# The opening of a 12-section transformer kernel: input and first weights at the head of the queues, the other constants later

## What was changed

x is loaded in two halves, first on SyncE's queue, with the weight tiles behind it. ScalarE's queue begins with the identity and with the first norm's gain, loaded as columns straight from HBM (1,024 single elements). Both halves of x are turned and scaled ahead of the first tile's split. The other constants are issued by ScalarE after it has split the first four tiles; their transposes stand in TensorE's program between tiles 2 and 3, and the copies, the angles and lambda follow on VectorE and ScalarE within the second and third group.

```diff
+        first_g = sb("first_g", [P, KC])
...
+        def norm_gain(sec, c):
+            return first_g[:, c:c + 1] if sec.index == 0 else gain(*norm_of(sec), c)
... SyncE
-            for dst, src, s in (*row_loads[6:], (lam_rows...), (sub_g...)):
-                sp.dma_start(dst, src).then_inc(s, 16)
-            sp.dma_start(x[:], a["x"][0].rearrange("(t p) n -> p t n", p=P)).then_inc(x_in, 16)
+            for t in range(NT):
+                sp.dma_start(x[:, t, :], a["x"][0, t * P:(t + 1) * P, :]).then_inc(x_in[t], 16)
... TensorE, first_group
-                            if t == 0 and h == 1 and kl == 2 and not slow_feed(prev, sec):
+                            if t == 0 and h == 1 and kl == 2 and prev is not None and not slow_feed(prev, sec):
                                 feed_x(prev, sec, 1)
... TensorE, attn
+                def turn_rows():
+                    pe.wait_ge(rows_in, 16 * len(row_loads))
+                    for c in range(KC):
+                        n = ROWS_AT[c]
+                        ins = pe.transpose(ps[:, 6 + c // 4, (c % 4) * P:(c % 4) * P + n], rows[0:n, c * P:(c + 1) * P], ident[0:n, 0:n])
+                    ins.then_inc(rowsT, 1)
                     wide(sec, 2 * p, 512, 0, 2 * (p % 2))
+                    if sec.index == 0 and p == 1:
+                        turn_rows()
                     if p == 2:
                         latents()
                     wide(sec, 2 * p + 1, 512, 1, 2 * (p % 2))
... TensorE, start (the transposes of the rows ahead of feed_x are gone)
-            pe.wait_ge(x_in, 16)
-            feed_x(None, sections[0], 0)
+            for t in range(NT):
+                pe.wait_ge(x_in[t], 16)
+                feed_x(None, sections[0], t)
... ScalarE, begin, after both feed_x
                 if prev is not None:
                     prepare(sec, -1)
                     prepare(sec, 0)
+                else:
+                    for c in range(-AHEAD, 1):
+                        prepare(sec, c)
+                    load_constants()
... ScalarE, attn
-                if sec.index == 0:
-                    for c in range(1 - AHEAD, 1):
-                        prepare(sec, c)
                 begin(prev, sec)
-                if sec.index == 0:
-                    angles()
                 act.wait_ge(rstd_ready.sem, rstd_ready.at(sec, 2))
...
                     if p == 2:
+                        act.wait_ge(gains_ready, 1)
...
                     prepare(sec, 2 * p + 1)
+                    if p == 1 and sec.index == 0:
+                        angles()
... ScalarE, start (load_constants issues all other constants)
-            prepare(sections[0], -AHEAD)
-            act.wait_ge(x_in, 16)
-            act.wait_ge(gains_ready, 1)
+            act.dma_start(ident[:], a["c_ident"]).then_inc(ident_in, 16)
+            with nc.allow_non_contiguous_dma(reason="one gain per input column"):
+                act.dma_start(first_g[:], a["ln1_g"][0].rearrange("(c p) -> p c", p=P)).then_inc(first_g_in, 16)
+            act.wait_ge(first_g_in, 16)
... VectorE, attn (columns, angles: the copies and the arithmetic that stood at the start)
-                if sec.index == 0:
-                    for c in range(1 - AHEAD, 1):
-                        prepare(sec, c)
                 begin(prev, sec)
                 if sec.index == 0:
-                    finish_setup()
+                    for c in range(-AHEAD, 1):
+                        prepare(sec, c)
...
                 evac(0)
                 prepare(sec, 1)
                 prepare(sec, 2)
+                if sec.index == 0:
+                    columns()
                 prepare(sec, 3)
+                if sec.index == 0:
+                    angles()
                 evac(1)
                 prepare(sec, 4)
+                if sec.index == 0:
+                    finish_setup()
```

More of the change, by code:

```diff
@@ L172, in build @@
         tmp, tmp2 = region(15360, 1024), region(0, 1024)
-        rows = region(0, 1024)
-        s_ang, s_n, s_r, s_inv = region(1024, NT, 128), region(1280, NT, 128), region(1536, NT, 128), region(1792, 128)
-        s_prod = region(1920, 128)
+        rows = region(11072, 1024)
+        s_ang, s_n, s_r, s_inv = region(8000, NT, 128), region(8256, NT, 128), region(8512, NT, 128), region(8768, 128)
+        s_prod = region(8896, 128)
         pr = region(0, NT, IN_COLS)
@@ L319, in build @@
         y_ready = Stage(sem("y_ready"), {"sc": 4})
-        x_in, ident_in, rope_in, masks_in = sem("x_in"), sem("ident_in"), sem("rope_in"), sem("masks_in")
+        first_g_in = sem("first_g_in")
+        x_in, ident_in, rope_in, masks_in = [sem(f"x_in{t}") for t in range(NT)], sem("ident_in"), sem("rope_in"), sem("masks_in")
         rows_in, pos_in, lam_in, inv_in = sem("rows_in"), sem("pos_in"), sem("lam_in"), sem("inv_in")
@@ L323, in build @@
         angle_ready, sin_ready, lam_sum, lam_exp = sem("angle_ready"), sem("sin_ready"), sem("lam_sum"), sem("lam_exp")
-        cos_ready = sem("cos_ready")
         halves_ready = sem("halves_ready")
@@ L446, in load @@
                 sp.dma_start(dst, view).then_inc(raw_in[slot], 16)
-            for dst, src, s in (*row_loads[6:],
-                                (lam_rows[:].rearrange("p l n -> p (l n)"), a["diff_lambda"].rearrange("(o l) a b -> o (l a b)", o=1).to_broadcast([P, DEPTH1 * 4 * CQ]), lam_in),
-                                (sub_g[:].rearrange("p l n -> p (l n)"), a["diff_subln_g"].rearrange("(o l) n -> o (l n)", o=1).to_broadcast([P, DEPTH1 * CV]), lam_in)):
-                sp.dma_start(dst, src).then_inc(s, 16)
-            sp.dma_start(x[:], a["x"][0].rearrange("(t p) n -> p t n", p=P)).then_inc(x_in, 16)
+            for t in range(NT):
+                sp.dma_start(x[:, t, :], a["x"][0, t * P:(t + 1) * P, :]).then_inc(x_in[t], 16)
             for sec in sections:
@@ L673, in attn @@
                 pe.wait_ge(lat_lo.sem, lat_lo.at(sec, 4))
+                pe.wait_ge(gains_ready, 1)
                 slot = tile_ready(sec, UQ)
@@ L919, in feed_x @@
             def feed_x(sec, t):
-                name, idx = norm_of(sec)
                 for c in range(KC):
@@ L924, in feed_x @@
                     act.activation(xT_h[:, c, t * P:(t + 1) * P], xT_bank(c, t), ACT.Copy,
-                                   scale=gain(name, idx, c)).then_inc(xT_hi.sem, 1)
+                                   scale=norm_gain(sec, c)).then_inc(xT_hi.sem, 1)
             def begin(prev, sec):
@@ L997, in angles @@
                 act.activation(lexp, lam4, ACT.Exp).then_inc(lam_exp, 1)
-                act.wait_ge(cos_ready, 1)
             def attn(prev, sec):
-                if sec.index == 0:
-                    for c in range(1 - AHEAD, 1):
-                        prepare(sec, c)
                 begin(prev, sec)
-                if sec.index == 0:
-                    angles()
                 act.wait_ge(rstd_ready.sem, rstd_ready.at(sec, 2))
@@ L1202, in sc, with load_constants @@
                         high(3)
[L1204 to L1209, removed]
-            prepare(sections[0], -AHEAD)
-            act.wait_ge(x_in, 16)
-            act.wait_ge(gains_ready, 1)
+            def load_constants():
+                for dst, src, s in (*row_loads,
+                                    (pos_i[:], a["positions_2"][0].rearrange("(t p) -> p t", p=P), pos_in),
+                                    (s_inv, a["c_invfreq"].to_broadcast([P, 128]), inv_in),
+                                    (lam_rows[:].rearrange("p l n -> p (l n)"), a["diff_lambda"].rearrange("(o l) a b -> o (l a b)", o=1).to_broadcast([P, DEPTH1 * 4 * CQ]), lam_in),
+                                    (sub_g[:].rearrange("p l n -> p (l n)"), a["diff_subln_g"].rearrange("(o l) n -> o (l n)", o=1).to_broadcast([P, DEPTH1 * CV]), lam_in),
+                                    (rope[:], a["c_rope"], rope_in), (masks[:], a["c_masks"], masks_in)):
+                    with nc.allow_non_contiguous_dma(reason="256 positions"):
+                        act.dma_start(dst, src).then_inc(s, 16)
+            act.dma_start(ident[:], a["c_ident"]).then_inc(ident_in, 16)
+            with nc.allow_non_contiguous_dma(reason="one gain per input column"):
+                act.dma_start(first_g[:], a["ln1_g"][0].rearrange("(c p) -> p c", p=P)).then_inc(first_g_in, 16)
+            act.wait_ge(first_g_in, 16)
             for prev, sec in pairs:
@@ L1369, in feed_x @@
                         vec.wait_ge(xT_hi.sem, xT_hi.at(sec, 8 * t + c + 2))
-                    stt(xT_l[:, c, t * P:(t + 1) * P], xT_bank(c, t), gain(name, idx, c),
+                    stt(xT_l[:, c, t * P:(t + 1) * P], xT_bank(c, t), norm_gain(sec, c),
                         xT_h[:, c, t * P:(t + 1) * P].bitcast(F32), ALU.mult, ALU.subtract).then_inc(xT_lo.sem, 1)
@@ L1417, in mlp, with columns, angles @@
                 vec.wait_ge(r2_ready.sem, r2_ready.at(sec, 1))
+            def columns():
+                vec.wait_ge(rowsT, 1)
```

(32 more changed lines are left out.)

## The program it belongs to

```python
h = rmsnorm(x, ln1_g[layer])        # x: 256 x 1024
proj = h @ w_in[layer]              # 1024 x 2336, split into the heads' inputs
...
cos, sin = jnp.cos(ang), jnp.sin(ang)   # positions, for retention, later
lam = jnp.exp(jnp.sum(lp[0] * lp[1])) - jnp.exp(jnp.sum(lp[2] * lp[3])) + lam_init
```

## Where the time went without the edit

| what | value |
|---|---|
| time, median of 3 | 2137.82 us (2137.1 to 2138.12) |
| the profiled execution | 2135.27 us, its span 2133.5 us |
| TensorE busy (PE) | 1995.6 us, 94% of the span |
| VectorE, ScalarE busy | 1323.9 us (62%), 972.9 us (46%) |
| chain that ended last | PE 83%, DVE 9%, ACT 5%, issue 2%, DMA 1% |
| PE busy from 0 to 33 us | 3.18 us, all of it transposes |
| PE busy from 33 to 90 us | 56.79 of 57 us |
| HBM traffic from 8 to 22 us | 375 to 388 GB/s |
| VectorE's setup of angles and lambda | from 22.71 to 26.11 us |
| VectorE's copies of the turned gains | 1.14 us for 8 |

### Profiler output for the unedited kernel

One profiled execution on the slowest core, in us unless ns is written; L12 is line 12 of the kernel. 1 busy time (PEld: TensorE's weight loads), 2 busy tenths in 40 slices (PEclk: granted clock), 3 DMA queues, 4 the chain that ended last, 5 costly groups with the idle time before them and its releaser, 6 DMA issues.

```text
span 2133.5 us, 25642 instructions
## 1 busy us (share of the span) xinstructions
PE 1995.6 (94%) x10412; PEld 1691.7 (79%) x10412; DVE 1323.9 (62%) x1721; ACT 972.9 (46%) x1265; POOL 77.7 (4%) x109
## 2 busy tenths in 40 slices
PE   4999999999999999999997589999999999999998
PEld 3778888877888787788877468888888888778887
DVE  4755665665655674566568946566675567556654
ACT  4544444553544534454447044445354453345443
POOL 0310000030000000000000000000000000000000
PEclk9989999989999999999998789999999999999999
DMA  5602665521665564456644117654556556535661
GB/s 200 203 9 89 207 196 179 174 81 40 207 191 185 188 196 151 140 171 195 192 134 140 68 40 227 192 187 164 182 183 188 187 181 205 170 121 170 196 197 61
DMA packets 196093, 340.58 MB, mean 160 GB/s; under 512 B 5701, under 2 KB 127177, under 8 KB 195976
## 3 DMA queue, kind: packets, MB, share of 16 engines
q1 hardware_dynamic: 193316, 331.27, 47.9%
q10 hardware_dynamic: 2660, 7.67, 1.0%
HBM read 337.87 MB, written 1.05 MB: 159 GB/s over the span
## 4 chain that ended last, share of the span: by engine, by line
PE 83%; DVE 9%; ACT 5%; issue 2%; DMA 1%; POOL 0%; SPq 0%; DVEq 0%; ACTq 0%
PE ps L472 18%; PE ps L474 17%; PE ps L473 17%; PE ps L580 13%; PE ps L578 7%; DVE arena L1656 3%; DVE w_lo L1312 2%; PE ps L577 2%; ACT w_hi L883 2%; PE ps L731 1%; PE ps L716 1%; PE ps L724 1%; ACT xT L924 1%; PE ps L723 1%; DMA w_raw<-w_in_dram 1%
## 5 line engine op out<-in xcount | busy, mean ns | idle before, releaser
L1312 DVE TENSOR_TENSOR w_lo<-w_raw,w_hi 128x2048 fp32r<-128x2048 f32 x316 | 723.1, 2293 | 285.0 <-ACT w_hi L883 284.4
L883 ACT ACTIVATE w_hi<-w_raw 128x2048 fp32r<-128x2048 f32 x316 | 601.3, 1913 | 142.0 <-PE ps L474 120.9
L472 PE MATMUL ps<-w_hi,u_h 128*128 128x512 f32 (+1 forms) x1056 | 418.0, 396 | 9.8 <-DVE u_l L1632 3.0
L580 PE MATMUL ps<-xT,w_hi 128*128 128x512 f32 x1176 | 419.2, 396 | 0.0
L474 PE MATMUL ps<-w_hi,u_l 128*128 128x512 f32 (+1 forms) x1056 | 413.1, 391 | 0.0
L473 PE MATMUL ps<-w_lo,u_h 128*128 128x512 f32 (+1 forms) x1056 | 412.9, 391 | 0.0
L578 PE MATMUL ps<-xT,w_lo 128*128 128x256 f32 x1344 | 347.3, 279 | 0.0
L472 PE MATMUL ps<-w_hi,xT 128*128 128x512 f32 (+2 forms) x800 | 287.9, 360 | 17.2 <-DVE xT L1370 17.2
L474 PE MATMUL ps<-w_hi,xT 128*128 128x512 f32 (+2 forms) x800 | 284.0, 355 | 0.0
L473 PE MATMUL ps<-w_lo,xT 128*128 128x512 f32 (+2 forms) x800 | 283.9, 355 | 0.0
L578 PEld LDWEIGHTS ps<-xT,w_lo 128*128 128x128 f32 x1344 | 253.4, 189 | 13.6
(11 more groups left out here) (190 smaller groups left out, 1892.1 us busy)
## 6 DMA issues: line engine op xcount, KB each, us to landing
w_raw<-mlp_w_dram SPq DMA_DIRECT2D x128, 1024.0 KB, 5.4
w_raw<-ret_w_in_dram SPq DMA_DIRECT2D x48, 1024.0 KB, 5.1
w_raw<-w_up_dram SPq DMA_DIRECT2D x32, 1024.0 KB, 5.5
w_raw<-w_down_dram SPq DMA_DIRECT2D x32, 1024.0 KB, 4.9
w_raw<-w_in_dram SPq DMA_DIRECT2D x16, 1024.0 KB, 5.6
w_raw<-ret_w_out_dram SPq DMA_DIRECT2D x16, 1024.0 KB, 4.9
w_raw<-cf_w_pw_dram SPq DMA_DIRECT2D x12, 1024.0 KB, 5.2
w_raw<-sc_w_in_dram SPq DMA_DIRECT2D x12, 1024.0 KB, 5.1
```

What stands on the lines that cost most here:

```text
L472: pe.matmul(dst, lh, rh, start=start, stop=False)
L580: ins = pe.matmul(ps[:, bank, :], w_hi[:, slot, wsl], both, start=False, stop=kc == KC - 1)
L883: act.activation(w_hi[:, slot, :], w_raw[:, slot, :], ACT.Copy).then_inc(hi_ready[slot], 1)
L1312: tt(w_lo[:, slot, :], w_raw[:, slot, :], w_hi[:, slot, :].bitcast(F32), ALU.subtract).then_inc(lo_ready[slot], 1)
```

## Measured

| | before | after |
|---|---|---|
| time, median of 6 runs | 2137.46 us (2135.8 to 2139.18) | 2124.41 us (2120.96 to 2127.3) |
| the profiled execution, its span | 2135.27, 2133.5 us | 2125.28, 2123.5 us |
| first weight matmul | 33.22 us | 20.97 us |
| VectorE's first rotation of 12 heads | 84.96 us | 73.97 us |

What follows compares the result with a forecast made beforehand. TensorE was taken to bound the kernel, with 83% of the chain of waits. Landing at about 8 us plus scaling, transposes and splitting made 18; a microsecond's allowance put the start near 19, 14 earlier, giving 2124 us, range 2118 to 2131.

Steps and rivals of the forecast that it cites:

- TensorE's start sets the end: Whole kernel: TensorE bounds it, so once the first weight matmul starts earlier, the later stages run 14 us earlier.
- The number, 2124 us: Whole kernel: the predicted time, range 2118 to 2131 us, with chance 0.93 of being faster by over 0.2%.
- a start 14 us earlier: Opening: the first weight matmul was to move from 33.22 us to near 19, 14 us earlier.
- x and the column gains landing at about 8 us: Opening loads: x and 1,024 single gain elements land at about 8 us, estimated from 1.8 and 11.0 us and 385 GB/s.
- a start "near 19": Opening: first weight matmul starts near 19 us, from 18 us of landing and engine work plus a microsecond.
- the allowance of a microsecond for a late tile: Opening: a microsecond added to the 18 us in case a weight tile lands late.
- Ten microseconds from the gains to the first matmul: Opening, after landing: first xT half 2.2 plus 0.7 us, second half about 3, first tile's parts 1.9 and 2.3.
- A microsecond saved in the first group and given back by turning the gains: First group: second half's transposes leave it, saving 1 us; turning the gains between two tiles gives that back.
- The moved setup fits beside TensorE: Second group: VectorE gains some 5 us, ScalarE two table loads; nearly all fits where ScalarE idles 3.39 us, VectorE as much.
- The strongest way to end slower: Before tile 3: TensorE waits for twelve constant loads, perhaps landing 20 us late, ending at about 2144 us; slower's chance 0.03.

## Afterwards

### Why the prediction was right, and where it missed

**The main cause.** The first weight matmul starts at 20.97 us instead of 33.22, and TensorE, which bounds the rest, takes nearly all of that along. Two parts of the change bring it, and each alone brings most of the earlier start. In the first weight matmul's start (us), and the median time:

| | splits of four tiles first | x first, then one tile |
|---|---|---|
| constants ahead in the queues | 33.69, 2137.54 us | 24.14, 2127.92 us |
| x and tiles ahead | 22.21, 2130.57 us | 20.97, 2124.41 us |

Both put back, with the setup left late, the kernel took 2137.54 us, a ratio of 0.9997 (0.9988 to 1.0007) to before. The new order of the loads alone brings the start 11.5 us forward, the new order of splitting alone 9.6, both together 12.7 and not 21: with four tiles first the start hangs on the landing of the fourth tile (29.05 or 17.57 us by the order of the loads); with x first it hangs on the first tile's landing at 19.85 with the constants ahead, and on the column gains' landing at 10.85 with x ahead. The two parts shorten the same wait.

In the time the parts bring 7.0 us (loads) and 9.6 (splitting) of 13.1. With the new loads and four tiles split first TensorE takes 56.4 us from its first weight matmul to the first rotation of 12 heads, and 53.0 after the whole change. Of these 3.4 us it waits 2.06 for the angles, whose constants are issued 12.7 us later there; 0.8 go to turning the second half of x between two matmuls, 0.4 to two more matmuls at its slow level.

**TensorE's start sets the end: right.** The prediction held that what the first weight matmul gains, the end gains. The start moved by 12.25 us and VectorE's first rotation of 12 heads, some 52 us later, by 10.99. From there to the end the six profiled kernels take 2048.2 to 2050.1 us, whatever their opening: up to 2048.5 where the mean granted clock was 0.967, 2049.2 or more where it was 0.964. The profiled pair, 0.967 before and 0.964 after, differs by 10.0.

**The number, 2124 us, was hit in part by luck.** It came from a start 14 us earlier, and the trace shows 12.25 there and 11 at the rotation. The medians moved by 13.05, but single executions spread over 6.3 us after the change and 3.4 before.

**x and the column gains landing at about 8 us: the term that was mis-sized.** x was early enough; its first half was turned from 4.86 us, as soon as the identity landed. The 1,024 gain elements took 9.7 us and landed at 10.85, 2.9 later than estimated. With the load left out, and the first norm's gain with it, the start fell to 17.02, 3.95 earlier, and the time to 2121.57 us. The estimate went by the identity's 1.8 us and x's 11.0 and has no term for what streams on the other queue at the same time: with x streaming there the identity itself, still first on its queue, took 4.1. This is what turned a start "near 19" into 20.97; the allowance of a microsecond for a late tile was not needed, since with four tiles split first on the same loads the first tile was there at 9.32.

**Ten microseconds from the gains to the first matmul: right.** Scaling both halves, turning the second and splitting one tile took from 10.88 to 20.97, 10.1 us.

**A microsecond saved in the first group and given back by turning the gains: right in kind.** The second half's transposes had put 0.80 us between two matmuls (38.54 to 39.57, less the usual 0.23), the rows' transposes now take 0.64 on the chain.

**TensorE's slow level: a term that was missing.** The first matmuls stand 0.43 us apart, 512 columns at 1.2 GHz, later 0.23. Before, that lasted 2.69 us after 14.09 us of idling, now 5.29 us after 5.11 us of idling behind eight transposes; at 0.20 us for each of six more slow matmuls, 1.2 us. That is about what is lost between the start (12.25) and the rotation (10.99). It shows in the windows of the kernel after (us of the stretch, busy us and count of PE, PEld, DVE, ACT, POOL, granted clock, DMA share, GB/s):

```profile
22.00:24.00 2.00, 2.00 (x6) 1.61 (x5) 2.00 (x2) 1.99 (x2) 0.00 (x0) 1.00 0.89 253
...
28.00:30.00 2.00, 2.00 (x10) 1.67 (x9) 0.00 (x0) 0.38 (x2) 0.96 (x3) 1.00 1.06 380
```

Six matmuls touch the first two microseconds and ten the second, both "busy" and both under a granted clock of 1.00: the spacing tells the level here, the column doesn't. The Trainium skill, "TensorE: Matmul & The Clock Gate", section "Wait — 56ns, not 53.3ns?", has 426.7 ns between matmuls of 512 columns on the cold array and 215.7 on the warm one. The first agrees with the 0.43 us here, the second is a little under the 0.23.

**The moved setup fits beside TensorE: right, but barely.** The prediction had the angles, lambda and two table loads fit into idle time of VectorE and ScalarE, such as 3.39 us in which ScalarE waited for TensorE. It put these into the second group of matmuls, while they lie in the third. From 21 to 51 us TensorE was busy 30.00 of 30.00 us. ScalarE waited 4.09 us for the angles, and released TensorE's latent transposes 1.4 us before their turn came; 0.27 of the 3.39 us were left. With four tiles split first, which also issued the constants 12.7 us later, the same chain cost TensorE 2.06 us. That the setup's move would itself earn something was not claimed and did not happen.

**The strongest way to end slower: did not come.** It was that TensorE, which waits for all twelve loads of constant rows ahead of tile 3, might stand there for 20 us. It reached their transposes at 40.03 and did not wait.

### What to carry to other kernels

Draw the opening as two paths, loads and engine work, up to the first matmul, and ask what each part brings with the other already in place: here the parts brought 11.5 and 9.6 us of start alone and 12.7 together. Ask too what the parts do behind that matmul: the one that brought more of the start brought less of the time. Work taken off the front earns nothing while a load's landing ends later than it. After such a change, look for what lands last of the few things the first instruction needs, however small it is.

### What was not expected of the hardware

- The same load of 4 KB as single elements took 2.9 and 3.2 us in the two kernels with the constants ahead of x, and 9.7 in the two with x and weights streaming on the other queue from the start. Packets under 512 B fell from 6757 to 5717 by the two pages when this load alone was left out. The Trainium skill, "DMA: Bandwidth & Descriptors", section "Issuing engines are not separate DMA queues", says that DMAs from several engines run on the same 16 DMA engines and interleave, and its "Rules for kernel authors" that a non-contiguous last dimension becomes one descriptor per element. The fall of 1,040 packets agrees with the second, for 1,024 elements; the longer landing fits the first, though no run here isolates it.
- The constants cost the stream more than their bytes. All loads of ScalarE's queue in the first 40 us after the change, the constants among them, are 1.09 MB, 2.8 us at 385 GB/s. Yet with four tiles split first in both, the first tile landed 10.3 us later with the constants ahead (19.66 against 9.32) and the fourth 11.5 (29.05 against 17.57). From 2 to 8 us the queues moved 93, 81 and 117 GB/s before in steps of 2 us, and 274, 299 and 346 after. The single elements seem no large part of it: before the change, without them, the first tile was there only at 18.56. Which of the small rows cost most wasn't separated. On the chains that ended last the fourth tile's load begins 6.0 us later (9.45 against 3.46) and takes 5.5 longer (start us, us):

```profile
9.45 19.57 DMA w_raw<-w_in_dram
...
3.46 14.09 DMA w_raw<-w_in_dram
```

- The stretch at TensorE's slow level differs from one opening to another and does not follow the idling ahead of it: 2.69 us after 14.09 us of idling before, 5.29 after 5.11 after the change, 3.16 after 5.10 without the gains' load, 6.11 after 15.15 with four tiles split first.
